# Moving one store in SyncE's queue, and one more wait on TensorE, in a two-layer hybrid decoder step

**Profile.** One profiled execution on the slowest core, in us unless ns is written; L12 is line 12 of the kernel. 1 busy time (PEld: TensorE's weight loads), 2 busy tenths in 40 slices (PEclk: granted clock), 3 DMA queues, 4 the chain that ended last, 5 costly groups with the idle time before them and its releaser, 6 DMA issues.

```text
span 3052.5 us, 56730 instructions
## 1 busy us (share of the span) xinstructions
PE 2724.6 (89%) x22522; PEld 1527.5 (50%) x22522; DVE 1424.6 (47%) x3976; ACT 790.8 (26%) x1875; POOL 651.1 (21%) x651
## 2 busy tenths in 40 slices
PE   6999899999999959999599978999999997899980
PEld 3445566666665533333244456776666554333320
DVE  3211677766653452222442056677665535322227
ACT  0101245555532001111110024555555210011110
POOL 1000011111100025555310011111111000555533
PEclk9998799999999969999799968999999998899995
DMA  7112243323232539998641133333222326699956
GB/s 285 71 39 97 49 128 116 101 94 93 84 131 85 198 133 360 372 364 299 265 180 48 39 95 98 120 95 111 93 89 80 144 78 244 221 360 361 363 189 218
DMA packets 171843, 503.08 MB, mean 165 GB/s; under 512 B 48412, under 2 KB 89376, under 8 KB 146368
## 3 DMA queue, kind: packets, MB, share of 16 engines
q1 hardware_dynamic: 101760, 307.91, 29.2%
q0 software_dynamic: 50240, 120.23, 11.6%
q10 hardware_dynamic: 19584, 71.31, 5.9%
HBM read 629.93 MB, written 86.89 MB: 235 GB/s over the span
## 4 chain that ended last, share of the span: by engine, by line
PE 77%; DVE 11%; DMA 3%; ACT 3%; DVEq 3%; issue 2%; POOL 0%; SPq 0%; ACTq 0%; POOLq 0%
PE ps L841 70%; PE ps L838 7%; DVE grams L2227 1%; DMA c_x<-xd 1%; DVE S_all L2691 1%; DMA w_in<-in_w_in 1%; ACT PT L1693 1%; DVE c_x L2263 1%; DMA c_b<-ybd,dga 1%; ACT kT L1693 0%; DVEq L2692 0%; DVE krT L2714 0%; ACT S_all L1953 0%; DMA ybd<-yb 0%; DVE negm L2693 0%
## 5 line engine op out<-in xcount | busy, mean ns | idle before, releaser
L841 PE MATMUL ps<-w_slots,xbT 128*64 128x512 f32 (+1 forms) x2048 | 458.7, 601 | 18.6 <-DVE xbT L3172 18.6
L841 PE MATMUL ps<-hT,w_in 128*128 128x512 f32 x896 | 386.3, 593 | 1.2 <-ACT hT L1693 1.2
L768 POOL DMA_INDIRECT xb<-xd,idall x256 | 256.1, 1000 | 153.0 <-issue 80.7
L841 PEld LDWEIGHTS ps<-w_slots,xbT 128*64 128x64 f32 x2048 | 144.4, 138 | 287.3 <-issue 268.3
L841 PEld LDWEIGHTS ps<-hT,w_in 128*128 128x128 f32 x896 | 170.1, 191 | 210.8 <-issue 208.1
L841 PE MATMUL ps<-w_out,o_mixT 128*128 128x512 f32 x576 | 258.6, 595 | 1.3 <-DVE o_h L2991 1.3
L3172 DVE STREAM_TRANSPOSE xbT<-xb 128x1024 f32<-128x1024 f32 x64 | 79.7, 1245 | 361.0 <-DMA xb<-xd,idall 361.0
L841 PE MATMUL ps<-w_slots,hidT 128*64 128x512 f32 (+1 forms) x1024 | 231.8, 593 | 2.2 <-ACT hidT L1693 1.2
L841 PE MATMUL ps<-grams 64*64 64x64 f32 (+1 forms) x4624 | 177.2, 225 | 35.8 <-DVE grams L2227 29.5
L841 PEld LDWEIGHTS ps<-grams 64*64 64x64 f32 (+1 forms) x4624 | 156.9, 138 | 63.3 <-issue 27.6
L1693 ACT ACTIVATE kT<-ps 128x512 f32<-128x512 f32 x256 | 138.5, 593 | 139.9 <-PE ps L838 139.9
(11 more groups left out here) (399 smaller groups left out, 4283.2 us busy)
## 6 DMA issues: line engine op xcount, KB each, us to landing
w_slots<-in_w_gu SPq DMA_DIRECT2D x64, 2048.0 KB, 12.6
w_slots<-in_w_dn SPq DMA_DIRECT2D x64, 1024.0 KB, 6.8
ybd<-yb ACTq DMA_DIRECT2D x64, 512.0 KB, 8.1
pd<-stage SPq DMA_DIRECT2D x56, 256.0 KB, 2.5
out_y<-c_h ACTq DMA_DIRECT2D x27, 512.0 KB, 2.7
w_in<-in_w_in SPq DMA_DIRECT2D x6, 2048.0 KB, 28.3
o_mixT<-mixd SPq DMA_DIRECT2D x18, 512.0 KB, 4.0
o_h<-out_y SPq DMA_DIRECT2D x18, 512.0 KB, 4.9
```

Of the source, the lines that this page charges most:

```text
L768: pool.indirect_dma_start(xb[p % 2][:, 256 * q:256 * q + 256], None, x_quarters, bass.IndirectOffsetOnAxis(ap=idall[:, NE * q + p:NE * q + ...
L841: return pe.matmul(out, lhsT, rhs, start=start, stop=stop, skip_group_check=True)
```

**Old kernel.**

| what | before |
|---|---|
| time, median of 3 runs | 3055.94 us (3054.62 to 3057.37) |
| the profiled execution's own time | 3054.62 us |
| its span in the profile | 3052.5 us |
| TensorE matmul busy | 2724.6 us, 89% of the span |
| VectorE / ScalarE / GpSimd busy | 47% / 26% / 21% |
| mean granted TensorE clock | 0.943 |
| chain that ended last | PE 77%, DVE 11%, DMA 3%, ACT 3% |

**Task.**

```python
for l in range(DEPTH):                       # 2 layers; the same for prompt and sample rows
    p = h @ w_in[l]                          # 1024 -> MLA | RWKV-7 | short conv columns
    a_out = mla(p_mla)                       # 8 heads; the sample rows attend over 8192 cached, paged keys
    r_out = rwkv7(p_rwkv)                    # 4 heads of 64, state carried over tokens
    c_out = gate_b * conv3(gate_c * u)       # depthwise causal, width 3
    mix = concat([a_out, r_out, c_out], -1)  # (tokens, 1024): 512 + 256 + 256
    h = layer_norm(ALPHA * h + mix @ w_out[l])
    h = layer_norm(ALPHA * h + hier_moe(h))  # 4 groups x 8 experts, top-2
```

**Modification.** In SyncE's loop the store of `mixC` is moved from the middle of the next tile's turn to the end of its own: for tile i it now stands behind the load of `cvx` and ahead of the cache stores and loads of the following turn. A wait on the sample tile's "conv" is dropped, as the store that now precedes it waits for the same. On TensorE the first two key turns (k0 and k1) of the sample sequences 1 to 7 get a wait for step "a" of the attention in the same slot, where there was none. No arithmetic and no transfer is added or removed.

```diff
@@ -646,18 +646,15 @@
                         load_conv(l, 0)
                     elif i + 1 < NPT:
                         load_tile(l, i + 1)
-                    if i < NPT:
-                        store_mixC(l, i - 1 if i else NPT)
                     if 0 < i < NPT:
                         store_mixA(l, i - 1)
                     if i + 1 < NPT:
                         load_conv(l, i + 1)
                     if i == NPT - 1:
                         begin_output(l)
-                        store_mixC(l, i)
+                    store_mixC(l, i)
                     if i == NPT:
                         sp.wait_ge(dve_a.sem, dve_a.at(("a", l, NPT), "st0"))
-                        sp.wait_ge(dve_a.sem, dve_a.at(("a", l, NPT), "conv"))
                         sp.dma_start(o["sh_s"][l], shp[:].rearrange("p f t -> p (f t)")).then_inc(st_out, 16)
@@ -1313,6 +1310,8 @@
                         pe.wait_ge(act_b.sem, act_b.at(self.k, f"k{g - 2}"))
                     elif self.b == 0:
                         pe.wait_ge(act_a.sem, act_a.at(("a", self.l, NPT), "mixT"))
+                    else:
+                        pe.wait_ge(dve_b.sem, dve_b.at(("att", self.l, self.b - 1), "a"))
                     for j in range(4):
                         m = tr(Q[1 + c][:, P * j:P * j + P], ckvr[gg][:, 4 * (g % 4) + j, :])
                     self.done(m, f"k{g}")
```

**Outcome.** Slower: a run takes 0.6% more time than it did.

| | before | changed |
|---|---|---|
| median, 6 runs each | 3057.36 us (3054.62 to 3066.76) | 3076.06 us (3074.91 to 3085.28) |
| ratio to before, 95% interval | | 1.006 (1.0046 to 1.0074) |

The change costs about 19 us. The profiled execution of the changed kernel was a long one, 3093.30 us; some 13 us of its excess over the kernel before lie behind the slots of the second layer, far from the change, so only what falls inside the slots is read from it.

The account below looks back on a forecast made before the run. It took TensorE, busy almost without a gap in the slots, as the bound: new wait absorbed, late `xs` 0 to 4 us a layer, some 4 us in two layers, no gain; 3059 us, range 3053 to 3070.

Parts of the forecast that it names:

- The new wait on TensorE: k0 starts some 0.4 us later, waiting for step "a"; TensorE's 0.58 us idle behind k0 and k1 absorbs it.
- The chain: SyncE's queue to ScalarE: cache transfers and `rowt` behind the moved `mixC` store delay `xs`, then the key copies: 0 to 2 us.
- the landing of `xs`: SyncE's load: lands 5.2 us after leaving, at 494.5 to 496, later if it meets the gathers; ScalarE wants it at 494.25.
- the issue of `xs`: SyncE's queue: `mixC` store not before 484.52, about 1 us of issues, `out_kr` landing 3 to 5; `xs` leaves near 489 to 491.
- 0 to 1 us of waiting in each earlier slot: TensorE, slots with short attention: 0 to 1 us each, nothing in later ones; 0 to 4 us a layer.
- What TensorE forgives: Key copies on ScalarE: of their delay of 0 to 2 us, some 1 to 1.5 us does not reach TensorE.
- The other side: `xs` meets cache gathers, lands 3 us later, costs 2 to 3 us in most of twelve slots: near 3078 us; slower 0.32.

**Why the prediction was wrong.**

**The main cause.** The token-mixing stage runs in slots; slot x works on tile x and loads the 512 KB `xs` of tile x+1. Moving the `mixC` store put that load behind a wait that ends only late in the slot, and there the load meets GpSimd's gathers of cache keys. It lands late; ScalarE's step "th", the first use of `xs`, waits for it, the key copies stand behind "th" in ScalarE's program, and TensorE waits for the key copies: 14.2 us in six slots, none before. With the store moved and TensorE's new wait left out the kernel took 3077.05 us, 1.0059 times the time before; with the load of `xs` alone issued ahead of the moved store again it took 3056.17 us, 0.9989 times (interval 0.9974 to 1.0003). So the late `xs` is the whole of the loss that can be measured. One slot shows it too: slot 3 of the first layer took 65.49 us before and 72.74 in the changed kernel, 72.13 with the store moved alone, 65.48 with TensorE's new wait alone, 65.48 with `xs` put back ahead, and 66.12 with GpSimd's gathers held back until `xs` had landed.

**The new wait on TensorE was judged rightly.** The prediction said that the first two key turns, k0 and k1, would start 0.4 us later and that the idle time behind them would take this up. By the trace the wait was 0.43 us in slot 2, 6.1 us over 14 slots, and the waits for VectorE's `grams` fell by 30.2 - 22.6 = 7.6 us. The kernel with this wait alone ran at 1.0 times the time before (0.9985 to 1.0015).

**The chain was right, the landing of `xs` was the step that failed.** The prediction followed the chain correctly: `mixC` store, cache stores, `rowt`, `xs`, "th", key copies. It put the issue of `xs` 4.5 to 6.5 us behind the `mixC` store; in slot 3 it was less, 560.36 - 556.40 = 3.96 us, because `rowt` left 1.6 us after `out_kr` was issued and not 3 to 5. But it then took 5.2 us to landing, the median of loads that had run alone between gathers, and left 0 to 1 us of waiting in each earlier slot. In the changed kernel the loads of slots 1 to 6 of the first layer took 8.1, 7.7, 13.3, 7.9, 5.3 and 6.2 us, where the same loads had taken 5.0, 5.7, 8.3, 4.7, 4.9 and 5.4. TensorE waited 1.68, 0.80 and 5.50 us for key copies in slots 1, 2 and 3, and not in the later ones: only slot 2, from whose rows the sum was worked out, came out inside the 0 to 1 us. In slots 5 and 6 the load left over 3 us ahead of the gather; in slot 4 it left with it, but "th" comes later there, and ScalarE's wait of 1.0 us did not reach TensorE.

**That it was the gathers was tested.** With the gather of the fourth quarter of the keys and the two rope gathers behind it held back until `xs` had landed, and `xs` still issued as late, its landing over the span was 5.8 us in the median instead of 7.7, in slot 3 it was 8.5 us instead of 13.3, and the time 3063.49 us, 1.0011 times before (0.999 to 1.0031) instead of 1.006. Which of the three gathers does most of it stays open. The Trainium skill, page "DMA: Bandwidth & Descriptors", section "Issuing engines are not separate DMA queues", says that transfers started by the scalar, sync or gpsimd engine run on the same 16 DMA engines and interleave whichever engine started them. The traces agree: a load on SyncE's queue took 13.3 us with GpSimd's gathers in flight and 8.5 us without.

**The median hid a slow tile.** The `xs` load in slot 3, for tile 4, took 8.3 us in the kernel before as well, and 7.8 us in the second layer, against 4.7 to 5.9 us for tiles 1 to 3 and 5 to 7 of both layers. There it had 12 us to spare. In the changed kernel this one load made TensorE wait 5.50 us in the first layer and 3.9 us in the second. Why tile 4 is slower stays open.

**The clock added to it.** Behind the 5.50 us wait the granted clock was 0.57 for 5 us where it had been 1.00, and the slot grew by 7.25 us, 1.75 more than the wait; in the second layer a wait of 3.87 us went with a granted clock of 0.59 and then 0.50, and the slot grew from 65.80 to 73.29 us, 3.6 more than the wait. With the store moved alone, waits of 5.14 and 3.72 us in the same two slots went with granted clocks of 0.69 and 0.68 over 5 us, and the slots grew by 6.64 and 5.13 us, 1.5 and 1.4 more. That the lower clock makes up the difference is read from these rows; no run held it fixed. In that run the slots of both layers grew by 17.35 us in all, 14.1 us of it TensorE's waits for the key copies, against a measured loss of 3077.05 - 3060.12 = 16.93 us. In the long profiled execution of the changed kernel they grew by 22.4 us, more than the loss of 18.7 us between the medians. Of that, 2.25 us lie in slot 1 of the first layer, where the granted clock was 0.50 from 420 to 425 us, ahead of that slot's wait, which ended at 439.77; no other run's trace shows this there, so it is not put down to the change. The prediction had no term for the clock.

**What TensorE forgives was sized well.** The prediction estimated that 1 to 1.5 us of ScalarE's delay would not reach TensorE: in slot 2 ScalarE waited 2.13 us and TensorE 0.80, in slot 3 6.83 and 5.50, so 1.3 us each.

**The other side was named, with too little weight.** The prediction's strongest contrary case was that `xs` meets the gathers and the time goes to 3078 us; it measured 3076.06. That its figure came so near is in part luck: it spread the cost as 2 to 3 us over most of twelve slots, and it fell on slots 1 to 3 of each layer, more than half of it on slot 3.

**What to carry to other kernels.**

A transfer in an in-order queue is moved by every wait placed ahead of it: before moving a store, list the loads behind it, and compare the new time of issue plus landing with the first use. Take the landing from what else will be in flight at the new time, and from that very transfer's own row; a median over loads that ran undisturbed says little. A wait that ends inside idle time already there is free, as TensorE's new wait was here, and the row behind it shows how much it can take up.

**What the runs showed of the hardware that was not expected.**

A 512 KB load that lands in 4.7 to 5.9 us when it runs between gathers took 7.3 to 8.7 us when issued 0.7 to 1.2 us behind a gather (slots 1 and 2 of both layers), and one that needs 8.3 us undisturbed took 13.3. In the changed kernel stalls of TensorE of 5.50 and 3.87 us were followed by 5 to 10 us at a granted clock of 0.50 to 0.59, and the slots grew by 1.75 and 3.6 us more than the stalls themselves; with the store moved alone, stalls of 5.14 and 3.72 us came with 1.5 and 1.4 us more.
